# The convolution's group norm taken in quarters beside each head pair's, norm2's stores issued by GpSimd, and four score banks in block 0

## What was changed

- GpSimd, not ScalarE, issues the 48 stores of norm2's result, between its weight conversions.
- Block 0 of the second pass uses four score banks, and its next scores are issued before the filling, as in blocks 5 to 7.
- The convolution's group norm is cut into four quarters. Each goes with a head pair: its square comes after the pair's squares, its mean matmul after the pair's, in the second bank of the same score tile, and Ln and Exp after the pair's. In blocks 1 to 7 Exp and the scaling come a step later than Ln. The results of Ln and Exp are in `nt` alone.
- In block 0 VectorE squares the attention output, in the other blocks still ScalarE.
- The output projection takes the input rows in another order, and its first four groups do six of their eight matmuls before any does the last two, which need the last head pair and the last quarter.

```diff
             def gn_conv(i, n):
-                pe.wait_ge(a_gcs, 4 * i + n + 1)
-                ps = open_group(("gc", i, n), a_gcl, 4 * i + n + 1, n % 2 if i <= EARLY else 2 * (n % 2))
-                mm = e.matmul(ps[:], blk_b[:], sq[n % 2][:], start=True, stop=True)
...
-                rings = [FRING4 if i <= EARLY else FRING]
+                rings = [FRING4 if 1 <= i <= EARLY else FRING]
...
-                    t = tile_no[0] % 2 if i > EARLY else 0
+                    t = 0 if 1 <= i <= EARLY else tile_no[0] % 2
...
                 def gn_att(pr):
-                    pe.wait_ge(a_gsq, 8 * i + 2 * pr + 2)
-                    t = tile_no[0] % 2 if i > EARLY else 0
+                    if i == 0:
+                        pe.wait_ge(v_gsq, 2 * pr + 2)
+                    else:
+                        pe.wait_ge(a_gsq, 8 * (i - 1) + 2 * pr + 2)
+                    t = 0 if 1 <= i <= EARLY else tile_no[0] % 2
                     tile_no[0] += 1
                     ps = open_group(("ga", i, pr), a_gln, 4 * i + pr + 1, 2 * t)
                     e.matmul(ps[:], wa_b[0:65, :], osq[0][0:65, :], start=True, stop=False)
                     mm = e.matmul(ps[:], wb_b[:], osq[1][:], start=False, stop=True)
                     close_group(mm, ("ga", i, pr))
 
+                    pe.wait_ge(a_gcs, 4 * i + pr + 1)
+                    ps = open_group(("gc", i, pr), a_gcl, 4 * i + pr + 1, 2 * t + 1)
+                    mm = e.matmul(ps[:], blk_b[:], sq[2][:], start=True, stop=True)
+                    close_group(mm, ("gc", i, pr))
...
                 for s in range(len(steps)):
-                    if s + 1 < len(steps) and i > EARLY:
+                    if s + 1 < len(steps) and not 1 <= i <= EARLY:
                         qk(s + 1)
                     fill(total * (2 * s + 1) // (2 * len(steps)), (i, s))
-                    if s + 1 < len(steps) and i <= EARLY:
+                    if s + 1 < len(steps) and 1 <= i <= EARLY:
                         qk(s + 1)
                     pv(s)
                     fill(total * (2 * s + 2) // (2 * len(steps)), (i, s))
                     if s >= nkb and s % nkb == 2:
                         gn_att(s // nkb - 1)
-                    if s == 3 or (s == 5 and i > 0):
-                        gn_conv(i, s - 3)
-                        gn_conv(i, s - 2)
-                        if i == 0:
-                            gn_conv(i, 2)
-                            gn_conv(i, 3)
...
+        KORDER = (0, 4, 1, 5, 2, 6, 7, 3)
+        YT_AT = [2, 5, 8, 11, 3, 6, 9, 12]
+        NLATE = 6
...
             def out_proj(i):
...
+                for dc in range(8):
+
+                    if dc == 0:
+                        for d in range(4):
+                            part(d, 0, NLATE)
+                    part(dc, NLATE if dc < 4 else 0, 8)
...
-                    if i > 1 and 8 <= fc <= 11:
-                        store_h2(i - 1, 2 * fc - 16)
-                        store_h2(i - 1, 2 * fc - 15)
...
-                    if s == 2:
-                        gc_square(i, 0)
-                        gc_square(i, 1)
-                    if s == 4:
-                        gc_rstd(i, 0)
-                        gc_square(i, 2)
-                        gc_square(i, 3)
-                    if s == (4 if i == 0 else 6):
-                        gc_rstd(i, 2)
                     if s >= nkb and s % nkb == 1:
                         ga_square(i, s // nkb - 1)
+                        gc_square(i, s // nkb - 1)
                     if s >= nkb and s % nkb == 3:
                         gn_ln(i, s // nkb - 1)
+                        gc_ln(i, s // nkb - 1)
+                    if s >= nkb and s % nkb == (3 if i == 0 else 4):
+                        gn_exp(i, s // nkb - 1)
+                        gc_exp(i, s // nkb - 1)
...
+            def ga_square0(pr):
+
+                if pr > 0:
+                    dve.wait_ge(pe_done, G.end[("ga", 0, pr - 1)])
+                for half, np_ in ((0, 65), (1, 128)):
+                    dve.wait_ge(v_po, 2 * pr + half + 1)
+                    e.tensor_tensor(osq[half][0:np_, :], osb[half][0:np_, :], osb[half][0:np_, :],
+                                    ALU.mult).then_inc(v_gsq, 1)
...
+            def store_h2(i):
+                for dc in range(8):
+                    gp.wait_ge(a_h2, 8 * (i - 1) + dc + 1)
+                    e.dma_start(out=hm_d[i][:, dc * TB:(dc + 1) * TB], in_=sq[dc][:]).then_inc(d_hms[dc], 16)
+
+            stored = 1
             for c, (name, out_ap, in_ap) in enumerate(todo):
 
                 t = 2 * NFC + 128 * c // len(todo)
+                while stored < NB - 1 and t >= NFC * (stored + 1) + 9:
+                    store_h2(stored)
+                    stored += 1
                 gp.wait_ge(pe_done, G.end[("u1", t // NFC, t % NFC)])
                 conv(name, out_ap, in_ap)
```

More of the change, by code:

```diff
@@ L228, in build_program @@
         v_yT, v_k, v_z, v_v, v_cum, v_g = sem("v_yT"), sem("v_k"), sem("v_z"), sem("v_v"), sem("v_cum"), sem("v_g")
-        v_bias, v_po, v_out, v_f = sem("v_bias"), sem("v_po"), sem("v_out"), sem("v_f")
+        v_bias, v_po, v_out, v_f, v_gsq = sem("v_bias"), sem("v_po"), sem("v_out"), sem("v_f"), sem("v_gsq")
         G = Banks(pbanks)
@@ L362, in ffn1 @@
                         close_group(mm, ("d1", i, h, dc))
-            def gn_conv(i, n):
-                pe.wait_ge(a_gcs, 4 * i + n + 1)
-                ps = open_group(("gc", i, n), a_gcl, 4 * i + n + 1, n % 2 if i <= EARLY else 2 * (n % 2))
-                mm = e.matmul(ps[:], blk_b[:], sq[n % 2][:], start=True, stop=True)
-                close_group(mm, ("gc", i, n))
             tile_no = [0]
@@ L548, in out_proj, with part @@
             def out_proj(i):
-                for dc in range(8):
+                def part(dc, n0, n1):
                     wname = ("o", i, dc // 2)
                     wv = unit(wname)[:, 0:2048].rearrange("p (k f) -> p k f", k=8)
-                    ps = open_group(("out", i, dc), v_out, 8 * i + dc + 1)
-                    for n_, kc in enumerate((4, 5, 6, 7, 0, 1, 2, 3)):
-                        pe.wait_ge(v_yT, 12 * i + (kc - 3 if kc >= 4 else 4 + 2 * kc + 2))
+                    if n0 == 0:
+                        open_group(("out", i, dc), v_out, 8 * i + dc + 1)
+                    ps = G.tile(("out", i, dc))
+                    for n_ in range(n0, n1):
+                        kc = KORDER[n_]
+                        pe.wait_ge(v_yT, 12 * i + YT_AT[kc])
                         mm = e.matmul(ps[:], wv[:, kc, (dc % 2) * 128:(dc % 2 + 1) * 128], yT[:, kc, :],
                                       start=(n_ == 0), stop=(n_ == 7))
-                    close_group(mm, ("out", i, dc))
-                    unit_used(wname, ("out", i, dc))
+                    if n1 == 8:
+                        close_group(mm, ("out", i, dc))
+                        unit_used(wname, ("out", i, dc))
+                for dc in range(8):
[3 more added lines that the diff above has]
+                    part(dc, NLATE if dc < 4 else 0, 8)
                     if dc == 2 and 0 < i < NB - 1:
@@ L602, in square @@
                 elif kind == "n3":
-                    act.wait_ge(pe_done, G.end[("ga", i, 3)])
+                    act.wait_ge(pe_done, G.end[("gc", i, 3)])
                     act.wait_ge(v_out, 8 * i + dc + 1)
                 else:
-                    act.wait_ge(pe_done, G.end[("ga", min(i + 1, NB - 1), 3)])
+                    act.wait_ge(pe_done, G.end[("gc", min(i + 1, NB - 1), 3)])
                     act.wait_ge(v_yT, 12 * min(i + 2, NB))
@@ L649, in h2 @@
                              scale=1.0).then_inc(a_h2, 1)
[L651 to L654, removed]
             def h3(i, dc):
@@ L691, in ffn1, with gc_ln, gc_exp @@
                 h1(i + 1)
-            gcr = [nt[0], nt[1], rs[0], rs[1]]
             def gc_square(i, n):
                 act.wait_ge(v_cv, 4 * i + n + 1)
[L697 to L703, removed]
+                if n > 0:
+                    act.wait_ge(pe_done, G.end[("gc", i, n - 1)])
+                e.activation(sq[2][:], gsrc[n][:], AF.Square).then_inc(a_gcs, 1)
+            def gc_ln(i, n):
+                if n == 0 and i == 0:
                     act.wait_ge(v_nm2, 8 * (NB - 1))
-                else:
+                elif n == 0:
                     act.wait_ge(v_nm3, 8 * i)
[L707 to L713, removed]
+                elif n >= 2:
+                    act.wait_ge(v_yT, 12 * i + 3 * n - 3)
+                ps = group(("gc", i, n))
+                e.activation(nt[n % 2][:], ps[:], AF.Ln, bias=EPS, scale=1.0).then_inc(a_gcl, 1)
+            def gc_exp(i, n):
+                act.wait_ge(a_gcl, 4 * i + n + 1)
+                e.activation(nt[n % 2][:], nt[n % 2][:], AF.Exp, scale=-0.5).then_inc(a_gcr, 1)
             def gn_ln(i, pr):
@@ L717, in gn_ln, with gn_exp @@
                 ps = group(("ga", i, pr))
```

(35 more changed lines are left out.)

## The program it belongs to

```python
h = modulate(rmsnorm(x, norm1_g), sh1, sc1)
x = x + 0.5 * g1 * swiglu(h, ffn1_w_gate, ffn1_w_up, ffn1_w_down)
h = modulate(rmsnorm(x, norm2_g), sh2, sc2)
x = x + g2 * hybrid_mixer(h, ...)
h = modulate(rmsnorm(x, norm3_g), sh3, sc3)
x = x + 0.5 * g3 * swiglu(h, ffn2_w_gate, ffn2_w_up, ffn2_w_down)
return rmsnorm(x, final_g)

# hybrid_mixer
q, k, v, f_logit, gate_b, gate_c, xc = split(h @ w_in)
att = softmax(causal(q @ k.T / 8 + F[t] - F[s])) @ v     # F = cumsum(log_sigmoid(f_logit + bias)), 8 heads
cv = gate_b * short_conv(gate_c * xc, conv_w)            # 512 channels, 3 taps
y = rmsnorm(concatenate([att, cv]).reshape(..., 16, 64), group_norm_g)
return y.reshape(..., 1024) @ w_out
```

## Where the time went without the edit

| | before |
| --- | --- |
| time, median of 3 runs | 3154.84 us (3146.51 to 3594.89) |
| the profiled execution, its time | 3146.32 us |
| its span on the slowest core | 3144.8 us |
| TensorE matmul busy | 2890.4 us, 92% |
| ScalarE busy | 1542.7 us, 49% |
| VectorE busy | 1124.0 us, 36% |
| GpSimd busy | 67.7 us, 2% |
| chain that ended last: TensorE / ScalarE / issue / VectorE | 82% / 7% / 5% / 3% |

### One profiled run, no edit

The page is one execution under the profiler, slowest core; times in us unless marked ns, Lnnn a source line. Parts: engine busy times, 40 slices in busy tenths (PEclk is TensorE's granted clock), DMA queues, the critical chain, the costliest instruction groups (busy, mean ns, idle before and its releaser), DMA issues.

```text
span 3144.8 us, 42584 instructions; the slowest of 8 cores (3133.8 to 3144.8 us)
## 1 busy us (share of the span) xinstructions
PE 2890.4 (92%) x13572; PEld 1250.7 (40%) x13840; DVE 1124.0 (36%) x1832; ACT 1542.7 (49%) x2539; POOL 67.7 (2%) x146
## 2 busy tenths in 40 slices
PE   4899998999989969999998998998999999999997
PEld 2344443444434424443343343334334333433343
DVE  4234233433432434343343243234224322521243
ACT  2022342332322445446546646655774777588631
POOL 2000000000000000000000000000000000000000
PEclk9999999999999969999999999999999999999998
DMA  8983865746646424353353353235225322512253
GB/s 211 222 224 95 191 131 141 191 115 174 153 115 162 133 86 141 112 184 126 97 186 104 99 157 129 86 103 175 75 83 178 101 74 71 191 53 70 82 178 109
DMA packets 114163, 417.19 MB, mean 133 GB/s; under 512 B 13536, under 2 KB 19680, under 8 KB 108384
## 3 DMA queue, kind: packets, MB, share of 16 engines
q1 hardware_dynamic: 86976, 300.13, 31.2%
q0 software_dynamic: 13152, 82.86, 12.7%
q10 hardware_dynamic: 13824, 31.46, 3.3%
HBM read 410.75 MB, written 72.37 MB: 154 GB/s over the span
## 4 chain that ended last, share of the span: by engine, by line
PE 82%; ACT 7%; issue 5%; DVE 3%; DMA 2%; ACTq 1%; another core or an unknown queue 0%; DVEq 0%; SPq 0%; POOL 0%; POOLq 0%
PE pb L343 17%; PE pb L436 17%; PE pb L361 10%; PE pb L448 9%; PE pb L505 7%; PE pb L483 5%; PE pb L419 5%; PE pb L396 3%; PE pb L556 3%; ACT pt L806 2%; PE pb L384 2%; PE pb L330 2%; ACTq L654 1%; DVE mod_acc L889 1%; PE pb L489 1%
## 5 line engine op out<-in xcount | busy, mean ns | idle before, releaser
L806 ACT ACTIVATE pt<-pb,biasT 128x512 bf16<-128x512 f32 (+3 forms) x1152 | 685.0, 649 | 316.3 <-PE pb L483 200.8
L436 PE MATMUL pb<-hF,wsl 128*128 128x512 bf16 x2751 | 720.2, 382 | 10.8 <-DVE sg L1079 5.7
L436 PEld LDWEIGHTS pb<-hF,wsl 128*128 128x128 bf16 x2816 | 259.0, 98 | 326.9 <-issue 65.7
L674 ACT ACTIVATE sl<-pb 128x512 bf16<-128x512 f32 x176 | 104.9, 596 | 571.0 <-PE pb L343 520.1
L361 PE MATMUL pb<-actT,wd 128*128 128x512 bf16 x1378 | 318.1, 389 | 36.6 <-DVE actT L961 32.8
L505 PE MATMUL pb<-pt,Vc 128*128 128x512 bf16 (+3 forms) x1120 | 327.7, 368 | 25.2 <-ACT pt L806 13.7
L448 PE MATMUL pb<-actT,wsl 128*128 128x512 bf16 x1371 | 338.4, 379 | 2.5 <-issue 0.6
L343 PE MATMUL pb<-hT,W1g 128*128 128x512 bf16 x1380 | 333.1, 381 | 7.2 <-ACT hT L638 3.8
L1079 DVE SCALAR_TENSOR_TENSOR sg<-th,pb 128x512 bf16<-128x512 f32 x176 | 121.1, 688 | 605.3 <-ACT th L775 536.7
L343 PE MATMUL pb<-hT,W1u 128*128 128x512 bf16 x1378 | 333.3, 382 | 4.4 <-DMA W1u<-w1u 2.6
L483 PE MATMUL pb<-qT,KT 64*128 64x512 bf16 (+3 forms) x1152 | 217.1, 373 | 71.5 <-ACT pt L806 26.8
(11 more groups left out here) (126 smaller groups left out, 2141.9 us busy)
## 6 DMA issues: line engine op xcount, KB each, us to landing
wsl<-sin SPq DMA_DIRECT2D x88, 512.0 KB, 4.8
wsl<-s2g SPq DMA_DIRECT2D x88, 512.0 KB, 3.7
wsl<-s2u SPq DMA_DIRECT2D x88, 512.0 KB, 3.6
ada_late<-ada ACTq DMA_DIRECT2D x48, 512.0 KB, 7.0
wsl<-s2d SPq DMA_DIRECT2D x64, 384.0 KB, 3.1
wd<-s1d SPq DMA_DIRECT2D x56, 384.0 KB, 20.7
wsl<-s2d SPq DMA_DIRECT2D x64, 320.0 KB, 2.8
wd<-s1d SPq DMA_DIRECT2D x56, 320.0 KB, 3.3
```

The lines of the kernel that those rows point to most:

```text
L436: mm = e.matmul(ps[:], wv[:, kc, (fc % 2) * 128:(fc % 2 + 1) * 128], hF[:, kc, :], start=(kc == 0), stop=(kc == 7))
L806: e.activation(pt[(2 * s + half) % 6][:, n0:TB], ps[:, n0:TB], AF.Exp, bias=biasT[:, kb, h:h + 1], scale=0.125).then_inc(a_p, 1)
```

## A guess before measuring

In three places TensorE ends last but stands waiting for others; in block 0 ScalarE's remaining work is the bound. Gains of 30 + 10 + 18 = 58 us off 3154.8 give about 3097 us, range 3064 to 3142.

## Measured

Change in run time: -2.9%.

The changed kernel takes 3058.59 us (median of 4 runs, 3053.86 to 3243.7) where the kernel before takes 3150.68 us (median of 4). The ratio of the comparable runs is 0.9708, with a 95% interval of 0.9678 to 0.9738. (On this chip one die sometimes runs at a lower granted clock; the runs above 3200 us are of that kind and stay out of every ratio here.) The forecast was 3097 us, 58 us off; it became 92 us.

A forecast was written before the change was run, and what follows sets the result against it.

The forecast's parts named there:

- the later blocks: Blocks after block 0: the separate convolution norm's 25.6 us of waits end, a second Ln costs some back; net about 18 us gained.
- The price of the second Ln: Later blocks: a second Ln must end before the score tile is free, 21 times 0.6 us, about 12 us lost.
- The output projection: Later blocks: 24 matmuls come before the last pair is needed, which covers most of the projection's 7.0 us of waiting.
- Block 0: Block 0's attention: four score banks and squares off ScalarE gain 10 us, with ScalarE's remaining work as the bound.
- The stores: First FFN: norm2's stores on GpSimd take away about half of TensorE's 63.9 us of waits for actT and mod_acc, 30 us.
- The risk that I named: GpSimd's stores land late; next norm1's squares hold ScalarE over 20 us in each of six blocks, giving about 3220 us.

## Looking back

### Why the prediction was wrong on the size and right on the direction

**The main cause of the measured outcome** is that the convolution's group norm left the first eight steps of each attention, where ScalarE, not TensorE, set the pace. (A step is one head pair at one block of keys.) ScalarE was busy there for 161.9 of 185.5 us over blocks 1 to 7; after the change it is busy for 94.3 of 133.9 us. With the norm put back there, these steps took 189.9 us and the kernel 3095.3 to 3105.5 us: about half of the 92 us gone. With the same work put on ScalarE alone, on data that nobody reads, they took 190.1 us. The stores are the second cause, about 31 us: with them alone put back on ScalarE the first pass took 1067.9 us for 1038.1, and the profiled execution 3086.8 us for 3053.9.

**The step that failed: the later blocks, forecast 18 us, measured 54.** I priced the norm at 25.6 us, what TensorE waited under the names of the norm's own instructions: nt, rs, and pt in front of the norm's matmuls. These steps got 51.6 us shorter without it. TensorE's idle time in them fell by 37.3 us (185.5 less 139.2, against 133.9 less 124.9). Some 9 us of that had stood under the name of the exponentials alone: TensorE's waits for pt at the score and value matmuls of these steps were 17.4 us before and are 8.0 us now. Its busy time fell by 14.3 us. Of that some 6 to 11 us are the 28 norm matmuls, at 0.22 to 0.38 us each, which only moved. The rest fits the clock: the granted clock of these steps was 0.93 in block 5 and 0.84 in block 7 before, and 1.00 in both after. In block 5 TensorE stood for 2.39 us until 2196.89 us, and from 2197.0 to 2200.4 us the granted clock was 0.53; three matmuls of L436 took 1.34 us there, and 0.81 us in the changed kernel, where TensorE had not stood: the lower level, 1.2 GHz, against 2.4. A look at ScalarE's share of these steps, 87%, would have pointed to its work as what sets their time, whatever TensorE's waits are called. The rest of the 54 us: the later steps took 8.0 us more, the output projections of blocks 1 to 7 took 8.2 us less, and 2 us lie elsewhere.

**The price of the second Ln**, which must end before the score tile is free, was put at 12 us. The later steps take 8.0 us more, which also holds the norm's matmuls that moved into them, and the wait for the pair's Ln grew by 4.3 us: somewhat less than I put it at.

**The output projection.** I counted on most of its 7.0 us of waiting for the last pair; the projections got shorter by 9.7 us. With the groups done one after another, eight matmuls each, they were 13.5 us longer than before the change.

**Block 0**, forecast 10 us with ScalarE's remaining work as the bound, measured 7.4. It did lose ScalarE's squares (30.1 to 23.9 us busy), but with 23.9 of 39.2 us ScalarE is not the bound: TensorE waits for VectorE there, twice about 3 us for osb. The wait for the last pair's squares stayed, 6.2 us for ScalarE's before and 6.3 us for VectorE's now.

**The stores** on GpSimd, forecast 30 us, measured 31.1, and 29.8 with the stores alone put back on ScalarE. The sum is right by luck: I took half of 63.9 us, of which 31.1 were waits for mod_acc, put down in part to VectorE being held behind ScalarE. All of these lie in the first 110 us, 240 us ahead of the first store, and they stayed (29.5 us). Only the 32.8 us for actT were open to the change, and 24.0 of them went. Part of the rest is TensorE's busy time: behind 350 us it was 684.5 us before and 679.3 after on core 5, whose matmul records are complete in both traces.

**The risk that I named**, stores that land late behind GpSimd's weight conversions and hold up the next norm, did not come. They landed in a median of 6.5 us; issued by ScalarE it had been 10.0 us.

The Trainium skill, ScalarE: Activation LUTs, section "Table sets: the hidden batching unit", lists Ln followed by Exp as one table load, since one set holds both. The trace agrees: the norm beside the pair's norm adds no load (L721 has 28, as L719 had before), and the 24 loads that the norm caused at the start are gone. Of the 51.6 us they explain little by themselves: 24 loads of 1.283 us added without the norm's passes cost 9.8 us in these steps and 5.0 us in the later ones.

### What to carry to other kernels

Before pricing a piece of work by the waits that carry its name, look at each engine's busy share in just that stretch. If an engine off the critical path by its share of the whole span (49% here) is at 87 to 92% in the stretch, most of its work there counts (here all but 12 to 16 us of it), and its cost also shows under other names and in a lower clock. Work that must be done on such an engine belongs where it has idle time. Look too at when the waits lie that a change is to remove: half of the waiting that I priced for the stores ended 240 us before the first of them. And where another engine waits for every activation of ScalarE, as in this first pass, DMA issues are better put on an engine with nothing urgent: 48 of them were worth 31 us.

### What the runs showed of the hardware that was not expected

- A DMA issue on ScalarE for a 128 KB store took 0.326 us at least, 0.398 in the median and 4.655 at most over 48 stores, 41.0 us in all. The same 48 from GpSimd took 0.539 to 0.590 us, 26.2 us in all, in both cases beside the same weight traffic (67 to 69% DMA share in the first pass).
- A switch of ScalarE's table cost its load and no more that the trace shows: the load started at 2181.30 us, as the square before it ended (2180.14 and 1.15), took 1.28 us, and the next instruction started at 2182.60. The Trainium skill, ScalarE: Activation LUTs, section "What ACT_TABLE_LOAD costs", gives about 1283 ns for the load, and the trace agrees with that. It adds about 1380 ns of draining for 2.66 us in all; here the measurement differs and decides.
- 24 table loads, 31 us of ScalarE's time, made the steps that they were put in 10 us longer, and the steps behind them 5 us: ScalarE had 39.6 us idle in the first and still had 23.7 with the loads.
